# The causal mask of the attention scores moved from a VectorE operation to a TensorE matmul

**Trace summary.** How to read it: one execution, slowest core, us unless ns; L and a number is a source line. 1 busy time by engine, 2 the same in 40 slices (tenths; PEclk the granted TensorE clock), 3 DMA queues, 4 the chain that set the end, 5 groups by cost and what they waited for, 6 DMA issues and landing times.

```text
span 470.4 us, 6527 instructions
## 1 busy us (share of the span) xinstructions
PE 443.4 (94%) x2232; PEld 332.8 (71%) x2232; DVE 303.9 (65%) x643; ACT 254.0 (54%) x484; POOL 75.4 (16%) x122
## 2 busy tenths in 40 slices
PE   5899999999859979999999999999799999999997
PEld 1576778788758755666577797898566578887875
DVE  5976469887897877667526873857876538722204
ACT  5555685667554666667617874862567645321100
POOL 4011140000000055655500000000155400000000
PEclk9999999999979999999999999999999999999999
DMA  7822234341141110000002225371400002842004
GB/s 255 305 91 90 90 91 134 98 126 46 45 135 45 49 42 1 1 3 0 1 6 85 66 78 171 91 205 64 134 3 0 2 5 86 302 146 89 0 1 178
DMA packets 12960, 39.52 MB, mean 84 GB/s; under 512 B 1792, under 2 KB 2048, under 8 KB 12672
## 3 DMA queue, kind: packets, MB, share of 16 engines
q1 hardware_dynamic: 12928, 39.11, 25.8%
HBM read 32.81 MB, written 2.10 MB: 74 GB/s over the span
## 4 chain that ended last, share of the span: by engine, by line
PE 77%; DVE 12%; issue 4%; ACT 2%; POOL 2%; DMA 1%; SPq 0%; POOLq 0%; DVEq 0%; ACTq 0%
PE bank L1142 12%; PE bank L1144 11%; PE bank L1143 11%; PE bank L1255 6%; PE bank L1237 5%; PE bank L1358 4%; PE bank L1356 4%; PE bank L1357 4%; PE bank L1228 3%; PE bank L1229 2%; PE bank L1153 2%; PE bank L1122 2%; PE bank L1172 2%; PE bank L1124 2%; PE bank L1123 2%
## 5 line engine op out<-in xcount | busy, mean ns | idle before, releaser
L1142 PE MATMUL bank<-xh,wh 128*128 128x512 f32 (+1 forms) x264 | 111.8, 424 | 0.0
L1144 PE MATMUL bank<-xh,wl 128*128 128x512 f32 (+1 forms) x264 | 104.3, 395 | 0.0
L1143 PE MATMUL bank<-xl,wh 128*128 128x512 f32 (+1 forms) x264 | 103.9, 393 | 0.0
L787 DVE TENSOR_TENSOR wl<-raw,wh 128x1024 fp32r<-128x1024 f32 x51 | 62.0, 1219 | 30.2 <-ACT wh L511 29.8
L511 ACT ACTIVATE wh<-raw 128x1024 fp32r<-128x1024 f32 x51 | 53.1, 1049 | 30.9 <-PE bank L1358 29.6
L983 DVE CUSTOM_DVE_ANT_0 bank<-bank,mask_row 128x128 f32<-128x128 f32 (+3 forms) x96 | 47.0, 495 | 25.4 <-PE bank L1229 25.0
L1142 PEld LDWEIGHTS bank<-xh,wh 128*128 128x128 f32 (+1 forms) x264 | 49.7, 188 | 14.9 <-issue 4.7
L1143 PEld LDWEIGHTS bank<-xl,wh 128*128 128x128 f32 (+1 forms) x264 | 49.5, 188 | 14.3 <-issue 3.9
L1144 PEld LDWEIGHTS bank<-xh,wl 128*128 128x128 f32 (+1 forms) x264 | 49.5, 187 | 11.7
L479 POOL TENSOR_SCALAR probs<-probs,rcp,gates 128x128 f32<-128x128 f32 (+3 forms) x52 | 31.7, 618 | 125.3 <-DVE rcp L999 125.2
L630 ACT ACTIVATE probs<-bank,negmax 128x256 f32<-128x256 f32 (+3 forms) x77 | 40.4, 526 | 16.4 <-DVE negmax L983 15.6
(11 more groups left out here) (202 smaller groups left out, 770.9 us busy)
## 6 DMA issues: line engine op xcount, KB each, us to landing
raw<-in_w_in SPq DMA_DIRECT2D x39, 512.0 KB, 3.3
raw<-in_w_out SPq DMA_DIRECT2D x12, 512.0 KB, 3.6
x_raw<-in_xT SPq DMA_DIRECT2D x8, 256.0 KB, 6.2
x_res<-in_x_tok SPq DMA_DIRECT2D x1, 2048.0 KB, 9.2
out_y<-y_out SPq DMA_DIRECT2D x8, 256.0 KB, 2.1
cmp_w_sb<-in_cmp_w SPq DMA_DIRECT2D x1, 1024.0 KB, 10.5
kh_fox<-kh_fox SPq DMA_DIRECT2D x8, 128.0 KB, 2.3
kl_fox<-kl_fox SPq DMA_DIRECT2D x8, 128.0 KB, 2.4
```

The source lines that it names most:

```text
L787: dve.tensor_tensor(wl[:, c % HL, :], raw[:, c % RAW, :], wh[:, c % HL, :].bitcast(F32), ALU.subtract).then_inc(wl_ready, 1)
L1142: pe.matmul(dst, hi, xh[:, k, :], start=(k == 0), stop=False)
L1143: pe.matmul(dst, hi, xl[:, k, :], start=False, stop=False)
L1144: mm = pe.matmul(dst, lo, xh[:, k, :], start=False, stop=(k == KT - 1))
```

**Starting point.**

| what | value |
| --- | --- |
| time, median of 3 runs | 473.05 us (472.21 to 474.64) |
| the profiled execution | 472.21 us, its span 470.4 us |
| TensorE matmuls | 443.4 us busy, 94% of the span |
| VectorE | 303.9 us busy, 65% |
| ScalarE | 254.0 us busy, 54% |
| GpSimd | 75.4 us busy, 16% |
| chain that ended last | TensorE 77%, VectorE 12%, issue 4% |

**Task.**

```python
# 8 NSA heads (selected and window branch) and 8 FOX heads, head size 64
s = jnp.einsum('bqhd,bshd->bhqs', qb, k) * ATTN_SCALE   # FOX: + cb[..., None] - c[:, :, None, :]
mask = s_pos[None, :] <= t[:, None]
s = jnp.where(mask, s, NEG_INF)                         # NEG_INF = -1e30
e = jnp.where(mask, jnp.exp(s - s.max(-1, keepdims=True)), 0.0)
p = e / jnp.maximum(jnp.sum(e, -1, keepdims=True), 1e-30)
o = jnp.einsum('bhqs,bshd->bqhd', p, v)
```

**Patch.** The mask of the diagonal block is added by a third matmul into the score bank (identity times mask, 128 columns). VectorE takes the maximum alone, with a plain reduction that no longer writes the scores back, and the scores keep their sign, so that the exponential has no scale of -1. ScalarE copies only the transposes of the last query tile; the others are VectorE's. The row of zeros ahead of the mask is gone, and the identity and the mask have copies of their own for the matmul.

```diff
--- before.py
+++ after.py
@@ -106,8 +106,9 @@
         cst = sb("cst", [P, CONST_W])
         chn = sb("chn", [P, CH_W])
         ident, block_mean = (cst[:, o:o + P] for o in (IDENT, BLOCK))
-        mask_row = sb("mask_row", [P, SEQ])
-        ones = mask_row[:, SEQ - P:]
+        ones = sb("ones", [P, P])
+        ident_r = sb("ident_r", [P, P], F32R)
+        mask_r = sb("mask_r", [P, P], F32R)
         head_sel_f = sb("head_sel_f", [P, HEADS * P], BF16)
         head_sel = head_sel_f[0:96, :].rearrange("p (h q) -> p h q", h=HEADS)
         log_f = head_sel_f[96:96 + HEADS, :].bitcast(F32)
@@ -350,8 +351,7 @@
             return lambda y: y[:, e, :], o_nsa[:, i, :]
 
         def copied_by_act(u):
-            t = unit(u)[3]
-            return t == NT - 1 or (t == NT - 2 and u % 2 == 1)
+            return unit(u)[3] == NT - 1
 
         def wait_pT(eng, u):
 
@@ -455,7 +455,7 @@
 
         @block.gpsimd
         def _(pool):
-            nc.gpsimd.memset(ones, 1.0).then_inc(ones_ready, 1)
+            nc.gpsimd.memset(ones[:, :], 1.0).then_inc(ones_ready, 1)
             nc.gpsimd.memset(eps1[:, :], EPS)
             nc.gpsimd.memset(half_eps[:, 0:1], -0.5 * EPS)
             nc.gpsimd.memset(half_eps[:, 1:2], -32 * EPS)
@@ -463,7 +463,6 @@
             nc.gpsimd.memset(one1[:, :], 1.0)
             nc.gpsimd.memset(c_parts[:, :], 0.0)
             nc.gpsimd.memset(k_cmp[:, :, :], 0.0)
-            nc.gpsimd.memset(mask_row[:, 0:SEQ - P], 0.0)
             nc.gpsimd.memset(v_cmp[:, :, :], 0.0)
             nc.gpsimd.memset(v_blocks[:, :, :], 0.0).then_inc(small_consts, 1)
             for k in POOL_SQUARES:
@@ -627,7 +626,7 @@
                 if q >= R_RING:
                     act.wait_ge(rcp_ready, q - R_RING + 1)
                 n = (t + 1) * P
-                act.activation(probs_of(u, 0, n), SCORE[u % S_RING][:, 0:n], ACT.Exp, scale=-1.0,
+                act.activation(probs_of(u, 0, n), SCORE[u % S_RING][:, 0:n], ACT.Exp,
                                bias=negmax[:, u % M_RING:u % M_RING + 1],
                                accum_out=rsum[:, q % R_RING, u % 2:u % 2 + 1]).then_inc(p_ready, 1)
 
@@ -637,7 +636,7 @@
                     if u is not None and copied_by_act(u):
                         act.wait_ge(pT_ready, u + 1)
                         wait_pT_buffer(act, u)
-                        act.activation(pT_of(u), PT[u % PTB][:, 0:(unit(u)[3] + 1) * P], ACT.Copy).then_inc(pT_act, 1)
+                        act.activation(pT_of(u), PT[u % PTB][:, :], ACT.Copy).then_inc(pT_act, 1)
                     if inside(s) is not None:
                         unit_exp(s)
 
@@ -979,11 +978,8 @@
                         dve.wait_ge(s_ready, s + 1)
                         if s >= M_RING:
                             dve.wait_ge(p_ready, s - M_RING + 1)
-                        scores = SCORE[s % S_RING][:, 0:n]
-                        dve.tensor_tensor_reduce(scores, scores, mask_row[:, SEQ - n:], scale=-1.0, scalar=3.0e38,
-                                                 op0=ALU.add, op1=ALU.min,
-                                                 accum_out=negmax[:, s % M_RING:s % M_RING + 1])\
-                           .then_inc(max_ready, 1)
+                        dve.tensor_reduce(negmax[:, s % M_RING:s % M_RING + 1], SCORE[s % S_RING][:, 0:n], AX.X,
+                                          ALU.max, negate=True).then_inc(max_ready, 1)
                     u = inside(s - T_LAG)
                     if u is not None and not copied_by_act(u):
                         n = (unit(u)[3] + 1) * P
@@ -1019,6 +1015,8 @@
             split_low(1)
 
             dve.wait_ge(const_loaded, 16)
+            dve.tensor_copy(ident_r[:, :], ident)
+            dve.tensor_copy(mask_r[:, :], cst[:, CAUSAL:CAUSAL + P])
             sel = work[0:96, 0:HEADS]
             link(dve.tensor_tensor(sel, cst[0:96, IDENT:IDENT + HEADS], cst[0:96, IDENT + 32:IDENT + 32 + HEADS],
                                    ALU.add))
@@ -1031,7 +1029,6 @@
             link(dve.tensor_tensor(csp[:, 0, :], csp[:, 0, :], csp[:, 1, :], ALU.add))
             dve.tensor_scalar(csp[:, 0, :], csp[:, 0, :], 4.0, None, ALU.mult).then_inc(csp_ready, 1)
             dve.wait_ge(x_sq_used, KT)
-            dve.tensor_copy(mask_row[:, SEQ - P:], cst[:, CAUSAL:CAUSAL + P])
             dve.memset(u_pad[:, :, 0:CONV - 1], 0.0)
             dve.wait_ge(std_ready, 1)
             dve.reciprocal(rstd_bc[:, :], rstd_bc[:, :]).then_inc(rstd_ready, 1)
@@ -1226,7 +1223,8 @@
                 if group == "fox":
                     pe.matmul(dst[:, 0:n], head_sel[:, h, :], c_parts[:, 0:n], start=True, stop=False)
                 pe.matmul(dst[:, 0:n], q, kh[:, 0:n], start=(group == "nsa"), stop=False)
-                pe.matmul(dst[:, 0:n], q, kl[:, 0:n], start=False, stop=True).then_inc(s_ready, 1)
+                pe.matmul(dst[:, 0:n], q, kl[:, 0:n], start=False, stop=False)
+                pe.matmul(dst[:, t * P:n], ident_r[:, :], mask_r[:, :], start=False, stop=True).then_inc(s_ready, 1)
 
             def unit_transpose(u):
                 pe.wait_ge(p_scaled, u + 1)
@@ -1281,7 +1279,7 @@
                     i = VECTOR_SQUARES.index(k)
                     pe.wait_ge(x_sq, i + 1)
                     square = qr[:, i % 2, :]
-                pe.matmul(MEAN[:, :], ones, square, start=(k == 0),
+                pe.matmul(MEAN[:, :], ones[:, :], square, start=(k == 0),
                           stop=(k == KT - 1)).then_inc(x_sq_used, 1)
             for c in range(NSA_END):
                 project(c)
```

**Predicted.** The prediction took TensorE to bound the kernel where the change acts: 13 us of added matmuls, 11 us of it in stretches TensorE fills, less 2 us regained, gave 482 us, slower by 2%, with a range of 475 to 487 us.

**Effect.** Run time went up by 0.6%.

The changed kernel takes 475.57 us (median of 9 runs, 474.77 to 476.95) against 472.80 us before (median of 9, 472.21 to 475.00): ratio 1.006, 95% interval 1.0046 to 1.0075, 2.8 us slower. The forecast was 482 us, 475 to 487: the time lies inside that range, at its lower end, and the loss is 2.8 us where 9 were forecast.

The account below looks back on a forecast made before the run.

Parts of the forecast that it names:

- the sum: Whole kernel: 11 us of added TensorE time less 2 us taken off, 9 us slower forecast, 482 us.
- TensorE sets the pace, so an added matmul makes the kernel slower: Where the change acts: TensorE busy 49.28 of 50 us and 24.78 of 25; chance of slower 0.82.
- The strongest opposing case: Four score banks set the pace, the new matmul falls into slack: about 470 us; chance of faster 0.1.
- the ring from scores through maximum and exponential: Four score banks: score matmul, maximum, exponential, next score matmul; lighter VectorE and ScalarE would shorten it, about 470 us.
- 0.14 us for each of the added matmuls, 13 us in all: TensorE, 96 units: one more weight load and 128-column matmul each, 96 x 0.14 = 13 us.
- 80 of 96 units lie in stretches that TensorE fills: Attention units: perhaps 80 lie where TensorE is full, so 11 us of the 13 count.
- a later score and an earlier maximum cancel in the fill: Fill and drain of both attention stages: score ready 0.14 us later, its maximum 0.14 us earlier, which cancels.
- 2 us come back from short idle times ahead of score and value matmuls and from a shorter way to the exponentials: TensorE: new matmul covers some small drains, shorter way to exponentials removes some score matmul waits; 2 us off.
- The maximum costs as much as the custom operation without the read, and the copies moved from ScalarE to VectorE matter little: VectorE, ScalarE: maximum costs 0.69 us, eight 0.14 us reads saved against one 0.49 us copy per eight units; worth little.

**Why the prediction was wrong: the direction right, the price of a matmul too high.**

The main cause of the 2.8 us is the mask matmul on TensorE. With it alone, VectorE and ScalarE working as before, the kernel took 475.72 us, as the changed kernel (475.57); without it, all else changed, 473.17 us, as the kernel before (473.05 beside it). The two attention stages lengthened by 2.7 us, from 115.22 to 117.93. The time fell inside the forecast range, but the loss is under a third of the 9 us that the sum gave, as the matmul was priced too high.

- *TensorE sets the pace, so an added matmul makes the kernel slower*: right. The strongest opposing case, that the ring from scores through maximum and exponential sets it and the kernel gets faster, is ruled out: taking work off VectorE and ScalarE, which shortens that ring alone, gained nothing, and the 8.2 us of idle time ahead of score loads, which the profile puts down to exponentials, lies, but for the first 0.9 us, under running value matmuls.
- *0.14 us for each of the added matmuls, 13 us in all*: this step failed. The 0.14 was taken from the step between matmuls of 128 columns with weights of their own, in short units and in runs of transposes. The mask matmul, behind a score matmul of 512 columns, delayed its successor by 0.06 us (starts at 223.92 and 223.98). Its weights were loaded under the long score matmul (from 223.69 to 223.88), and so cost no time of their own. Between 128-column matmuls the step was 0.11 us. By 0.06 us, 96 matmuls come to 5.8 us. With the mask matmul issued twice in each unit, the second one held its successor back for 0.12 us and cost 7.9 us in all: the price depends on the neighbours. The Trainium skill says in "TensorE: Matmul & The Clock Gate", section "Back-to-back issue gap", that in a stream of pairs of weight load and matmul both set the spacing, with an isolated gap of about 56 ns for 128 columns and about 81 ns sustained. The trace lies on either side of the sustained figure, 0.06 us behind a long matmul and 0.11 to 0.12 us in a row of short ones, and the measured steps decide here.
- *80 of 96 units lie in stretches that TensorE fills*: this failed too. "Filled" was read from 49.28 busy us of 50. In the fourth to seventh of the eight NSA pairs of heads, the time from one unit's first score matmul to the next's, averaged over these pairs and added up, went from 4.17 to 4.20 us for the four units with 128 or 256 keys, and from 4.53 to 4.73 us for the four with 384 or 512: short units took the matmul for 0.01 us each, long ones paid 0.05 us. In the third FOX pair both kinds paid 0.06 us (4.14 to 4.38 and 5.08 to 5.33 us). At these rates 64 NSA and 32 FOX units would cost 8 x 0.23 + 4 x 0.49 = 3.8 us; 2.7 was measured. The rest was taken up mostly in the first pairs of a stage: the first two FOX pairs grew by 0.32 us together instead of 0.98, and in the first three NSA pairs the idle time ahead of transposes that ends with GpSimd's scaled weights fell from 4.9 to 3.6 us. The forecast had a later score and an earlier maximum cancel in the fill; the earlier maximum alone gave nothing there (18.96 us for the first two FOX pairs before, 18.99 with all changed but the matmul).
- *2 us come back from short idle times ahead of score and value matmuls and from a shorter way to the exponentials*: the idle times did give, the shorter way did not. The idle time ahead of the weight loads of the value matmuls fell from 9.5 to 7.6 us, and without the mask matmul it stayed at 9.5; taking only work off VectorE and ScalarE moved the time by 0.1 us.
- *The maximum costs as much as the custom operation without the read, and the copies moved from ScalarE to VectorE matter little*: right: 681 against 689 ns for 512 columns, and 475.48 us with the copies put back.

Stretches shown as all busy had room for more matmuls: the sum needed the marginal price behind the actual neighbour, and an allowance for gaps inside rows shown as busy.

**What to carry to other kernels.**

Price an added matmul by the start-to-start times around the place where it goes: behind a long matmul it cost 0.06 us here, behind a short one 0.11 to 0.12, less what was already a gap. Do not read 49 busy us of 50 on TensorE as full: 39 more matmuls went into the same 50 us, though a pair of heads took 8.93 us in place of 8.70. Nor is idle time ahead of a weight load a standstill of TensorE: look whether matmuls run meanwhile. Taking work off VectorE and ScalarE, which did not set the pace, was worth nothing here, so the exchange was a loss from the start, if a small one. And look at single instructions behind a mean: one split of 51 made the whole difference between 1220 and 1241 ns.

**What the runs showed of the hardware that was not expected.**

An unused tile of one column, declared ahead of other tiles in SBUF, cost 2.4 us of 475.57. In the built programs every tile starts at a multiple of 32 bytes, so the tiles declared behind it moved by 32 bytes in each partition (xh, the input of the projections, among them), and the tiles of the split, raw, wh and wl, declared ahead of it, did not move. The attention stages did not grow (117.86 us with the tile, 117.93 without). The stretch between them went from 98.8 to 99.4 us, the one after FOX attention from 95.2 to 95.8 us, and the 512-column matmuls of the output projection from 394 to 396 ns. That TensorE reads more slowly from the moved tiles would fit, but no run here tells that from another cause.

The split of the weights went from 1220 to 1241 ns in the mean, in both kernels with the tile; the six without it, the kernel before among them, show 1219 or 1220. It is one operation of 51: where the ninth split started 0.05 to 0.06 us behind a GpSimd operation it took 2.33 us, and where it started 0.04 us ahead of it, it took 1.22 us and the GpSimd operation 2.33 in place of 1.30 us.
